# The FFN's down projection in whole chunks over borrowed PSUM banks

## The chip, the cores and the metric

One core of a Trainium2 chip runs the whole program in one launch. The metric is device time in microseconds (us), as the median of several executions. TensorE (PE) does the matmuls and PEld is its weight load; VectorE is DVE, ScalarE ACT, GpSimd POOL, and SyncE (SP) issues the DMAs. PSUM, where matmuls write, has eight banks of 512 fp32 columns for each of 128 partitions.

## The reference, cut to what matters

The program is one decoder layer for 1024 prompt tokens and 32 sample tokens together (T = 1056). The part that is changed runs twice in it, as FFN1 and FFN2, with different weights:

```python
f = (silu(u @ wg) * (u @ wu)) @ wd      # u: T x 1024, wg and wu: 1024 x 2816, wd: 2816 x 1024
h = h + 0.5 * rmsnorm(f) * post_gain    # the norm and the addition are done by the phase that follows
```

u is the normalised input. Between the two FFNs lie the input projection, attention over a prompt and over paged caches, a recurrent mixer and a merge. After FFN2 come a gated embedding and the last residual.

## The kernel before

All activations are kept transposed: 128 channels on the partitions, tokens along the free axis. The 1056 tokens are three blocks of TB = 352, so that a block fits a PSUM bank; the 1024 channels are KC = 8 chunks of 128. To keep fp32 accuracy every operand is split into a high part and a rest (`_hi`, `_lo`), and each product is three matmuls in a row, `mm3`: hi x hi, hi x lo, lo x hi, each with a weight load of its own.

`ffn_phase` walks over the 22 column blocks of the FFN's hidden dimension, two at a time, in steps s = 0 to 10; NS = 11. Step s computes four *up units* and then the down projection of the two hidden blocks that step s - 1 made:

- Units u = 0 and 2 are gate products into `ps_g` (three banks), u = 1 and 3 up products into `ps_u` (three banks). Each unit is 72 matmuls (3 blocks x 8 chunks x `mm3`), accumulated over the eight chunks of u.
- DVE reads the banks out: `gate_evac` (L562) and `up_evac` (L569), both times the norm's factor. ACT does silu (L502), DVE the product (L576), ACT rounds it to `hid_hi` (L505), DVE subtracts for `hid_lo` (L581).
- The down projection multiplies the two hidden blocks (units u = 4, 5 hold its weights) into all eight output chunks and adds to x. It runs in 24 tiles, n = 0 to 23, tile n being chunk n // 3 and token block n % 3. A tile is six matmuls into one of the two banks of `ps_d`, in turn; then `add_tile` on DVE (L588 a copy in the first step, L590 an addition of 352 columns afterwards) adds it into x. PE may begin tile n when tile n - 2 has been added:

```python
wait(pe, added, (s - 1) * 24 + (n - 1))
```

A last step s = NS has only a down projection. The order on each engine is written out by hand. In the DVE program the four operations that the next step needs (`up_evac`, `product` and `hidden_lo` of the second hidden block, and `split_lo` for the next step's unit 0) are put between the additions, one after each of tiles 0, 2, 4 and 6 (`between`).

Weights come by DMA as units of 512 KB into a ring of three slots, `raw[u % 3]`; ACT copies a unit to `w_hi` (L475, `split_hi`), DVE subtracts for `w_lo` (L479, `split_lo`). Slots 1 and 2 of a step's units 1 and 2 are used by units 4 and 5, so `split_hi` of unit 1 waits for the end of the previous down projection (`slot_free`). In step NS unit 4 is in slot 1, and its split waits for the end of step 10's down projection too.

Steps 0 to 2 are written out; steps 3 to 10 are four turns of a loop of two steps (on PE and SP; on ACT and DVE the loop covers 3 to 8). Step NS is written out. In it ACT squares each finished chunk of x for the next norm (`after.act_square`, L111), POOL adds up the squares of chunks 1 to 6 one after another (L118), and DVE adds those of chunk 7 last. Then the phase closes with a barrier, and the next phase begins with matmuls over that total (L257). `first_units` (units 0 and 1 of step 0) is the one place where PE goes over the three banks of a unit for each input chunk: three matmuls in a bank, then the next bank.

Of the kernel before, what the change touches and what calls it, by code (L numbers as in the profile page):

```python
# [14 lines left out]
P = 128  # L15
# [347 lines left out]
def ffn_phase(nc, env, name, x, g_col, wgu, wd, buf, x_src=None, old=None):  # L363
# [7 lines left out]
    with Phase(nc) as ctx:  # L371
# [17 lines left out]
        ps_d = ctx.enter_context(nc.psum_tensor(name + "_psd", [P, 2, 512], F32))  # L389
        nbanks = [ps_d[:, 0, :], ps_d[:, 1, :]]  # L390
# [4 lines left out]
        up_done, down_tile, added = sem("up_done"), sem("down_tile"), sem("added")  # L395
# [9 lines left out]

        def nth_in_slot(s, u):
            if u % 3 == 0:
                return s * 2 + (1 if u == 0 else 2)
# [38 lines left out]
        @block.sync  # L447
        def _(sp):
            def load(s, sv, u):

                wait(sp, lo_done, nth(s, u) - (1 if u == 0 and sv > 0 else 2 if sv == NS else 3))
                src = wgu[bass.ds(s * 4 + u, 1)] if u < 4 else wd[bass.ds(s * 2 + (u - 6), 1)]
                sp.dma_start(raw[:, u % 3, :], src.rearrange("a p n -> p (a n)")).then_inc(loaded[u % 3], 16)
# [12 lines left out]
            def step(s, sv):  # L466
                for u in units(s)[2 if sv == 0 else 0:]:
                    load(s, sv, u)

            steps(sp, step)  # L470

        def split_hi(act, s, u):
            act.wait_ge(loaded[u % 3], nth_in_slot(s, u) * 16)
            slot_free(act, s, u)
            act.activation(w_hi[:, u % 3, :], raw[:, u % 3, :], ACT.Copy).then_inc(hi_done, 1)  # L475

        def split_lo(dve, s, u):
            dve.wait_ge(hi_done, nth(s, u))
            dve.tensor_tensor(w_lo[:, u % 3, :], raw[:, u % 3, :], w_hi[:, u % 3, :],  # L479
                              ALU.subtract).then_inc(lo_done, 1)  # L480

        @block.scalar
        def _(act):
            if res is not None:
                for c in range(KC):
                    res_norm.act_square(act, x, c)
                res_norm.act_root(act, ps_d[:, 1, :])
                res_norm.act_rb(act, nbanks)
# [7 lines left out]
            norm.act_root(act, ps_d[:, 1, :])  # L496
            norm.act_rb(act, nbanks)

            def hidden(s, sv, j):
                k = s * 2 + j  # L500
                act.wait_ge(gate_out, k + 1)
                act.activation(gate, gate, ACT.Silu).then_inc(gate_silu, 1)  # L502
                act.wait_ge(prod_done, k + 1)
                wait(act, down_tile, (s - 1) * 24)
                act.activation(hid_hi[:, sv % 2, j, :], gate, ACT.Copy).then_inc(hid_hi_done, 1)  # L505

            def step(s, sv):
# [9 lines left out]
                if sv == NS:  # L517
                    for c in range(KC):
                        act.wait_ge(added, (s - 1) * 24 + NTB * (c + 1))
# [19 lines left out]
        def _(dve):  # L539
# [44 lines left out]
            def add_tile(s, sv, n):  # L584
                dve.wait_ge(down_tile, (s - 1) * 24 + (n + 1))
                a = x[:, n // NTB, (n % NTB) * TB:(n % NTB + 1) * TB]
                if sv == 1:
                    dve.tensor_copy(a, ps_d[:, n % 2, 0:TB]).then_inc(added, 1)  # L588
                else:
                    dve.tensor_tensor(a, a, ps_d[:, n % 2, 0:TB], ALU.add).then_inc(added, 1)  # L590

            def step(s, sv):
# [8 lines left out]
                if sv > 0:  # L601
                    split_lo(dve, s, 4)
# [6 lines left out]
                between = []  # L609
                if has_up:  # L610
                    gate_evac(s, 1)
                    between = [lambda: up_evac(s, 1), lambda: product(s, 1), lambda: hidden_lo(s, sv, 1)]
                    if not last_up:
                        between.insert(0 if sv == 0 else 3, lambda: split_lo(dve, s + 1, 0))
                if sv > 0:
                    wait(dve, added, (s - 1) * 24)
# [11 lines left out]
                for f in between:  # L628
                    f()
# [16 lines left out]
        def _(pe):  # L646
            if res is not None:
                for c in range(KC):
                    res_norm.pe_sum(pe, ps_d[:, 1, :], c)
                res_norm.pe_spread(pe, nbanks)  # L650

            def first_units():

                for c in range(KC):
                    pe.wait_ge(u_lo_ready, c + 1)
                    if c == KC - 1:
                        norm.pe_sum(pe, ps_d[:, 1, :], c)
# [9 lines left out]
                    if c < KC - 1:  # L667
                        norm.pe_sum(pe, ps_d[:, 1, :], c)
# [14 lines left out]
            def step(s, sv):  # L683
# [5 lines left out]
                if sv > 0:  # L689
                    if sv == 1:  # L690
                        pe.wait_ge(norm.rb_ready, 3)
                    pe.wait_ge(lo_done, nth(s, 5))
                    pe.wait_ge(hid_lo_done, s * 2)
                    par = (sv - 1) % 2
# [2405 lines left out]
```

## Time and profile before

| what | value |
|---|---|
| time, median of 3 runs | 3729.47 us (3724.98 to 3736.49) |
| span of the profiled execution, first to last instruction | 3731.6 us |
| PE busy | 3411.4 us (91%), 28749 matmuls |
| DVE, ACT, POOL busy | 1652.6 us (44%), 940.5 us (25%), 396.4 us (11%) |
| matmuls of the two down projections (`f_psd`, L79 to L81) | 3 x 1056, 350.8 + 342.1 + 341.8 us busy |
| additions of tiles (L590) | 480, 520 ns each |

For the profiled execution the profile gives its span alone; its time with what lies around the span is not listed apart from the three runs. Matmuls overlap: a matmul's listed duration (about 0.32 us) is twice the distance from one start to the next (about 0.16 us), so busy time of PE can't be summed to a time; start-to-start distances in the timeline can. The chain that ended last, as the page prints it, reaches back over less than 1% of the span, into the last phase only.

### The profile page before, as it was taken

The page shows a single profiled execution, that of the slowest core. Times are in us where ns is not written, and L with a number is a line of the kernel's source. Part 1 is how long each engine was busy: PE and PEld are TensorE (multiplying, and loading weights), DVE is VectorE, ACT ScalarE, POOL GpSimd, SP SyncE. Part 2 cuts the span into 40 slices and gives each one's busy share as a digit, 9 for nine tenths or more (in the row PEclk, how much of TensorE's full clock was granted, in tenths as well). Part 3 has the DMA queues.
Part 4 walks back from the last instruction along what each step waited for, and adds up shares of the span by engine and source line. Part 5 has one row for each costly group of instructions (what it writes and reads, how often), then busy time and mean ns, then how long its engine had stood idle before and what let it go on. Part 6 is the DMA issues. An engine that isn't in the chain of part 4 may idle for free. (4 is left out here: it accounts for less than half of the span.)

```text
span 3731.6 us, 69336 instructions
## 1 busy us (share of the span) xinstructions
PE 3411.4 (91%) x28749; PEld 3048.5 (82%) x28749; DVE 1652.6 (44%) x2947; ACT 940.5 (25%) x1651; POOL 396.4 (11%) x452
## 2 busy tenths in 40 slices
PE   7999999989999899989998888869979999999877
PEld 6999999978999735766665677759959999999866
DVE  3344334354222154434445777745053343343464
ACT  3111111122000103534443344433241111111231
POOL 0000000010000001013332343420010000000112
PEclk9999999989999898989998899979989999999988
DMA  2111011113222303017553010123031111111132
GB/s 106 35 57 46 34 52 46 40 52 134 91 91 91 130 14 116 9 57 237 192 195 105 18 32 26 20 99 118 29 135 46 51 40 45 51 40 46 38 128 100
DMA packets 118746, 279.25 MB, mean 75 GB/s; under 512 B 46036, under 2 KB 57108, under 8 KB 117940
## 3 DMA queue, kind: packets, MB, share of 16 engines
q1 hardware_dynamic: 100052, 199.87, 15.9%
q0 software_dynamic: 18432, 75.51, 5.8%
q8 instruction: 210, 3.44, 0.4%
q14 instruction: 52, 0.43, 0.0%
HBM read 231.41 MB, written 43.80 MB: 74 GB/s over the span
## 5 line engine op out<-in xcount | busy, mean ns | idle before, releaser
L79 PE MATMUL f_psg<-f_u_hi,f_w_hi 128*128 128x352 f32 x1056 | 347.7, 329 | 47.5 <-DVE f_u_lo L359 23.4
L590 DVE TENSOR_TENSOR c_x<-c_x,f_psd 128x352 f32<-128x352 f32 x480 | 246.4, 520 | 318.9 <-PE f_psd L81 318.9
L79 PE MATMUL f_psd<-f_hid_hi,f_w_hi 128*128 128x352 f32 x1056 | 350.8, 332 | 18.1 <-DVE c_x L590 9.7
L475 ACT ACTIVATE f_w_hi<-f_raw 128x1024 fp32r<-128x1024 f32 x132 | 136.8, 1054 | 912.0 <-PE f_psd L81 352.2
L81 PE MATMUL f_psg<-f_u_hi,f_w_lo 128*128 128x352 f32 x1056 | 342.9, 325 | 0.0
L80 PE MATMUL f_psg<-f_u_lo,f_w_hi 128*128 128x352 f32 x1056 | 342.8, 325 | 0.0
L80 PE MATMUL f_psd<-f_hid_lo,f_w_hi 128*128 128x352 f32 x1056 | 342.1, 324 | 0.0
L81 PE MATMUL f_psd<-f_hid_hi,f_w_lo 128*128 128x352 f32 x1056 | 341.8, 324 | 0.0
L79 PE MATMUL f_psu<-f_u_hi,f_w_hi 128*128 128x352 f32 x1056 | 341.2, 323 | 0.4 <-DVE f_w_lo L479 0.4
L80 PE MATMUL f_psu<-f_u_lo,f_w_hi 128*128 128x352 f32 x1056 | 338.9, 321 | 0.0
L81 PE MATMUL f_psu<-f_u_hi,f_w_lo 128*128 128x352 f32 x1056 | 338.6, 321 | 0.0
L479 DVE TENSOR_TENSOR f_w_lo<-f_raw,f_w_hi 128x1024 fp32r<-128x1024 f32 x132 | 161.6, 1238 | 361.2 <-ACT f_w_hi L475 361.2
L79 PE MATMUL in_ps<-in_u_hi,inw_hi 128*128 128x352 f32 x864 | 284.3, 329 | 12.3 <-DVE in_u_lo L359 8.9
L81 PE MATMUL in_ps<-in_u_hi,inw_lo 128*128 128x352 f32 x864 | 282.0, 326 | 0.0
L80 PE MATMUL in_ps<-in_u_lo,inw_hi 128*128 128x352 f32 x864 | 280.5, 325 | 0.0
L79 PEld LDWEIGHTS f_psg<-f_u_hi,f_w_hi 128*128 128x128 f32 x1056 | 201.7, 191 | 59.5 <-DVE f_u_lo L359 30.4
L79 PEld LDWEIGHTS f_psd<-f_hid_hi,f_w_hi 128*128 128x128 f32 x1056 | 200.0, 189 | 34.8 <-DVE c_x L590 20.1
L118 POOL TENSOR_TENSOR n_total<-n_total,n_sq 128x1056 f32<-128x1056 f32 x18 | 44.5, 2475 | 1688.7 <-ACT n_sq L111 1688.7
L80 PEld LDWEIGHTS f_psg<-f_u_lo,f_w_hi 128*128 128x128 f32 x1056 | 202.2, 191 | 0.0
L81 PEld LDWEIGHTS f_psg<-f_u_hi,f_w_lo 128*128 128x128 f32 x1056 | 201.6, 191 | 0.0
L80 PEld LDWEIGHTS f_psd<-f_hid_lo,f_w_hi 128*128 128x128 f32 x1056 | 200.5, 190 | 0.0
L81 PEld LDWEIGHTS f_psd<-f_hid_hi,f_w_lo 128*128 128x128 f32 x1056 | 200.2, 190 | 0.0
(401 smaller groups left out, 7054.1 us busy)
## 6 DMA issues: line engine op xcount, KB each, us to landing
f_raw<-in_ffn_gu SPq DMA_DIRECT2D x88, 512.0 KB, 4.2
f_raw<-in_ffn_d SPq DMA_DIRECT2D x44, 512.0 KB, 3.9
proj<-in_out SPq DMA_DIRECT2D x36, 528.0 KB, 2.9
inw_raw<-in_w_in_units SPq DMA_DIRECT2D x36, 512.0 KB, 3.9
h<-c_x SPq DMA_DIRECT2D x24, 528.0 KB, 2.9
c_x<-proj SPq DMA_DIRECT2D x16, 528.0 KB, 4.5
mgw_raw<-in_merge_units SPq DMA_DIRECT2D x16, 512.0 KB, 4.8
plw_raw<-in_ple_units SPq DMA_DIRECT2D x8, 640.0 KB, 4.2
```

The costliest lines, as they stand in the source:

```text
L79: pe.matmul(out, w_hi, x_hi, start=start, stop=False)
L80: pe.matmul(out, w_hi, x_lo, start=False, stop=False)
L81: return pe.matmul(out, w_lo, x_hi, start=False, stop=stop)
L118: eng.tensor_tensor(total, total, self.buf.sq[:, c % 2, :], ALU.add).then_inc(self.added, 1)
L475: act.activation(w_hi[:, u % 3, :], raw[:, u % 3, :], ACT.Copy).then_inc(hi_done, 1)
L479: dve.tensor_tensor(w_lo[:, u % 3, :], raw[:, u % 3, :], w_hi[:, u % 3, :], ALU.subtract).then_inc(lo_done, 1)
L590: dve.tensor_tensor(a, a, ps_d[:, n % 2, 0:TB], ALU.add).then_inc(added, 1)
```

## The change

The down projection's unit becomes a whole chunk d (0 to 7) of all 1056 tokens over three banks. Even chunks use `ps_g`, odd ones `ps_u`. One DVE instruction adds 1056 columns from three banks (`add_chunk`). The two banks that `ps_d` had stay, for the norms (`ps_n`). PE waits before chunk d for the addition of chunk d - 2, before chunk 0 for the last gate evacuation of this step, before chunk 1 for the last up evacuation. Units 0 and 1 of the next step wait for the additions of chunks 6 and 7. On DVE `up_evac` and `product` stand before the first addition, `hidden_lo` after chunk 0's, the next step's `split_lo` after chunk 1's. In step NS unit 4 goes to slot 0, which is free after step 10's up units, and the chunks run in pairs: first half (unit 4) of both, then second half (unit 5) of both.

```diff
+        def slot(s, u):
+            return 0 if is_last(s) and u == 4 else u % 3
...
         def slot_free(eng, s, u):
-            if u == 0:
+            if u == 0 or is_last(s) and u == 4:
                 wait(eng, up_done, s * 4)
-            elif u in (1, 2):
-                wait(eng, down_tile, (s - 1) * 24)
-            elif isinstance(s, int) and s == NS:
-                wait(eng, down_tile, (s - 1) * 24)
+            elif u in (1, 2) or is_last(s):
+                wait(eng, down_done, (s - 1) * KC)
...
-            def add_tile(s, sv, n):
-                dve.wait_ge(down_tile, (s - 1) * 24 + (n + 1))
-                a = x[:, n // NTB, (n % NTB) * TB:(n % NTB + 1) * TB]
+            def add_chunk(s, sv, d):
+                dve.wait_ge(down_done, (s - 1) * KC + (d + 1))
+                a, part = x[:, d, :].rearrange("p (b t) -> p b t", b=NTB), down_banks[d % 2][:, :, 0:TB]
                 if sv == 1:
-                    dve.tensor_copy(a, ps_d[:, n % 2, 0:TB]).then_inc(added, 1)
+                    dve.tensor_copy(a, part).then_inc(added, 1)
                 else:
-                    dve.tensor_tensor(a, a, ps_d[:, n % 2, 0:TB], ALU.add).then_inc(added, 1)
...
-                    for n in range(24):
-                        add_tile(s, sv, n)
-                        if n % 2 == 0 and between:
-                            between.pop(0)()
+                    for d in range(KC):
+                        add_chunk(s, sv, d)
+                        if has_up and d == 0:
+                            hidden_lo(s, sv, 1)
+                        if has_up and d == 1:
+                            split_lo(dve, s + 1, 4 if last_up else 0)
...
             def up_unit(s, u):
...
+                if u < 2:
+                    wait(pe, added, (s - 1) * KC + (u - 1))
...
-                    for n in range(24):
-                        d, b = n // NTB, n % NTB
-                        w, t = slice(d * P, (d + 1) * P), slice(b * TB, (b + 1) * TB)
-                        wait(pe, added, (s - 1) * 24 + (n - 1))
-                        for j in range(2):
-                            mm = mm3(pe, ps_d[:, n % 2, 0:TB], w_hi[:, 1 + j, w], w_lo[:, 1 + j, w],
-                                     hid_hi[:, par, j, t], hid_lo[:, par, j, t], j == 0, j == 1)
-                        mm.then_inc(down_tile, 1)
+                    def down(d, j):
+                        w, ps = slice(d * P, (d + 1) * P), down_banks[d % 2]
+                        for b in range(NTB):
+                            t = token_block(b)
+                            mm = mm3(pe, ps[:, b, 0:TB], w_hi[:, slot(sv, 4 + j), w], w_lo[:, slot(sv, 4 + j), w],
+                                     hid_hi[:, (sv - 1) % 2, j, t], hid_lo[:, (sv - 1) % 2, j, t], j == 0, j == 1)
+                        if j == 1:
+                            mm.then_inc(down_done, 1)
+
+                    for d in range(0, KC, 2):
+                        for k in range(2):
+                            wait(pe, added, (s - 1) * KC + (d + k - 1))
+                            if d == 0 and sv < NS:
+                                pe.wait_ge(up_out if k else gate_out, s * 2 + 2)
+                            down(d + k, 0)
+                            if sv < NS:
+                                down(d + k, 1)
+                        if sv == NS:
+                            if d == 0:
+                                pe.wait_ge(lo_done, nth(s, 5))
+                            for k in range(2):
+                                down(d + k, 1)
```

## Rows read from the trace of the kernel before

**Rows 1.** Spans and granted clock, by core.
```profile
core 0: 3731.6 us, clock 0.950
```

**Rows 2.** Windows, FFN1 then FFN2: length, busy by engine (instructions), PEclk, DMA share, GB/s.
```profile
52.00:820.00 768.00, 748.17 (x4608) 738.41 (x4608) 311.69 (x415) 117.59 (x113) 13.79 (x6) 0.99 0.13 43
2768.00:3533.00 765.00, 749.68 (x4608) 740.47 (x4608) 311.79 (x414) 117.80 (x114) 13.48 (x6) 0.99 0.13 43
```

**Rows 3.** Waits of weight loads, FFN1 then FFN2: releaser, us in total, times, longest.
```profile
PEld f_psd L79 <- DVE c_x L590: 10.1, 18, 0.6
PEld f_psg L79 <- issue: 8.6, 3, 3.0
...
PEld f_psd L79 <- DVE c_x L590: 10.0, 18, 0.6
PEld f_psg L79 <- issue: 8.1, 2, 4.5
```

**Rows 4.** Timeline of PE, step 2: start, duration, line, operation [idle before].
```profile
185.44 0.32 PE L79 MATMUL f_psu<-f_u_hi,f_w_hi 128*128 128x352 f32 x1
...
196.88 0.32 PE L79 MATMUL f_psd<-f_hid_hi,f_w_hi 128*128 128x352 f32 x1
...
199.60 0.32 PE L81 MATMUL f_psd<-f_hid_hi,f_w_lo 128*128 128x352 f32 x1
200.28 0.43 PE L79 MATMUL f_psd<-f_hid_hi,f_w_hi 128*128 128x352 f32 x1 [0.36 <-DVE c_x L590]
...
221.22 0.32 PE L79 MATMUL f_psg<-f_u_hi,f_w_hi 128*128 128x352 f32 x1
```

**Rows 5.** Timeline of DVE in the same down projection.
```profile
198.55 1.25 DVE L569 TENSOR_TENSOR n_sq<-f_psu,n_rb 128x1056 f32<-128x1056 f32 x1
...
200.57 1.25 DVE L576 TENSOR_TENSOR n_sq<-n_sq 128x1056 f32<-128x1056 f32 x1
...
202.98 1.26 DVE L581 TENSOR_TENSOR f_hid_lo<-n_sq,f_hid_hi 128x1056 fp32r<-128x1056 f32 x1
...
205.01 1.22 DVE L479 TENSOR_TENSOR f_w_lo<-f_raw,f_w_hi 128x1024 fp32r<-128x1024 f32 x1
```

**Rows 6.** Groups by form, DVE, whole span: busy, mean ns | idle before.
```profile
L590 DVE TENSOR_TENSOR c_x<-c_x,f_psd 128x352 f32<-128x352 f32 x480 | 246.4, 520 | 318.9 <-PE f_psd L81 318.9
...
L562 DVE TENSOR_TENSOR n_sq<-f_psg,n_rb 128x1056 f32<-128x1056 f32 x44 | 55.2, 1254 | 185.9 <-PE f_psg L81 185.9
```

**Rows 7.** Timeline of PE in first_units: first and last of nine matmuls, three banks.
```profile
44.37 0.32 PE L79 MATMUL f_psu<-f_u_hi,f_w_hi 128*128 128x352 f32 x1
...
45.65 0.32 PE L81 MATMUL f_psu<-f_u_hi,f_w_lo 128*128 128x352 f32 x1
```

**Rows 8.** Timeline of PE, end of step 10's and all of step NS's down projection, FFN1.
```profile
790.17 0.32 PE L81 MATMUL f_psd<-f_hid_hi,f_w_lo 128*128 128x352 f32 x1
794.09 0.66 PE L79 MATMUL f_psd<-f_hid_hi,f_w_hi 128*128 128x352 f32 x1 [3.60 <-DVE f_w_lo L479]
...
819.40 0.32 PE L81 MATMUL f_psd<-f_hid_hi,f_w_lo 128*128 128x352 f32 x1
```

**Rows 9.** Timelines of ACT, POOL and DVE at the end of step NS, FFN1.
```profile
817.45 1.09 ACT L111 ACTIVATE n_sq<-c_x 128x1056 f32<-128x1056 f32 x1 [1.78 <-DVE c_x L590]
...
818.61 2.44 POOL L118 TENSOR_TENSOR n_total<-n_total,n_sq 128x1056 f32<-128x1056 f32 x1 [0.39 <-ACT n_sq L111]
...
819.77 0.52 DVE L590 TENSOR_TENSOR c_x<-c_x,f_psd 128x352 f32<-128x352 f32 x1 [0.43 <-PE f_psd L81]
821.43 1.26 DVE L118 TENSOR_TENSOR n_total<-n_total,n_sq 128x1056 f32<-128x1056 f32 x1 [1.15 <-ACT n_sq L111]
```

**Rows 10.** Timeline of PE, first matmul after a loop turn: steps 5, 5 (FFN2), 9 (FFN2).
```profile
364.05 0.42 PE L79 MATMUL f_psg<-f_u_hi,f_w_hi 128*128 128x352 f32 x1 [2.60 <-DVE f_w_lo L479]
...
3077.82 0.32 PE L79 MATMUL f_psg<-f_u_hi,f_w_hi 128*128 128x352 f32 x1
...
3361.51 0.42 PE L79 MATMUL f_psg<-f_u_hi,f_w_hi 128*128 128x352 f32 x1 [3.32 <-DVE f_w_lo L479]
```

More of the change, by code:

```diff
@@ L388, in ffn_phase @@
         ps_u = ctx.enter_context(nc.psum_tensor(name + "_psu", [P, NTB, 512], F32))
-        ps_d = ctx.enter_context(nc.psum_tensor(name + "_psd", [P, 2, 512], F32))
-        nbanks = [ps_d[:, 0, :], ps_d[:, 1, :]]
+        ps_n = ctx.enter_context(nc.psum_tensor(name + "_psn", [P, 2, 512], F32))
+        nbanks = [ps_n[:, 0, :], ps_n[:, 1, :]]
+        down_banks = [ps_g, ps_u]
         loaded = [sem(f"loaded{i}") for i in range(3)]
@@ L394, in ffn_phase @@
         u_hi_ready, u_lo_ready = sem("u_hi_ready"), sem("u_lo_ready")
-        up_done, down_tile, added = sem("up_done"), sem("down_tile"), sem("added")
+        up_done, down_done, added = sem("up_done"), sem("down_done"), sem("added")
         gate_out, gate_silu, up_out = sem("gate_out"), sem("gate_silu"), sem("up_out")
@@ L404, in nth, with is_last @@
             return s * 6 + (u - 1)
+        def is_last(s):
+            return isinstance(s, int) and s == NS
+        def slot(s, u):
+            return 0 if is_last(s) and u == 4 else u % 3
         def nth_in_slot(s, u):
-            if u % 3 == 0:
-                return s * 2 + (1 if u == 0 else 2)
+            if slot(s, u) == 0:
+                return s * 2 + (1 if u == 0 or is_last(s) else 2)
             if isinstance(s, int) and s == 0:
@@ L452, in load @@
                 src = wgu[bass.ds(s * 4 + u, 1)] if u < 4 else wd[bass.ds(s * 2 + (u - 6), 1)]
-                sp.dma_start(raw[:, u % 3, :], src.rearrange("a p n -> p (a n)")).then_inc(loaded[u % 3], 16)
+                n = slot(sv, u)
+                sp.dma_start(raw[:, n, :], src.rearrange("a p n -> p (a n)")).then_inc(loaded[n], 16)
             if x_src is not None:
@@ L472, in split_hi @@
         def split_hi(act, s, u):
-            act.wait_ge(loaded[u % 3], nth_in_slot(s, u) * 16)
+            n = slot(s, u)
+            act.wait_ge(loaded[n], nth_in_slot(s, u) * 16)
             slot_free(act, s, u)
-            act.activation(w_hi[:, u % 3, :], raw[:, u % 3, :], ACT.Copy).then_inc(hi_done, 1)
+            act.activation(w_hi[:, n, :], raw[:, n, :], ACT.Copy).then_inc(hi_done, 1)
         def split_lo(dve, s, u):
+            n = slot(s, u)
             dve.wait_ge(hi_done, nth(s, u))
-            dve.tensor_tensor(w_lo[:, u % 3, :], raw[:, u % 3, :], w_hi[:, u % 3, :],
-                              ALU.subtract).then_inc(lo_done, 1)
+            dve.tensor_tensor(w_lo[:, n, :], raw[:, n, :], w_hi[:, n, :], ALU.subtract).then_inc(lo_done, 1)
         @block.scalar
@@ L495, in _ @@
                 norm.act_square(act, x, c)
-            norm.act_root(act, ps_d[:, 1, :])
+            norm.act_root(act, ps_n[:, 1, :])
             norm.act_rb(act, nbanks)
@@ L503, in hidden @@
                 act.wait_ge(prod_done, k + 1)
-                wait(act, down_tile, (s - 1) * 24)
+                wait(act, down_done, (s - 1) * KC)
                 act.activation(hid_hi[:, sv % 2, j, :], gate, ACT.Copy).then_inc(hid_hi_done, 1)
@@ L518, in step @@
                     for c in range(KC):
-                        act.wait_ge(added, (s - 1) * 24 + NTB * (c + 1))
+                        act.wait_ge(added, (s - 1) * KC + (c + 1))
                         act.wait_ge(hid_lo_done, s * 2)
@@ L582, in hidden_lo @@
                                   ALU.subtract).then_inc(hid_lo_done, 1)
-            def add_tile(s, sv, n):
-                dve.wait_ge(down_tile, (s - 1) * 24 + (n + 1))
-                a = x[:, n // NTB, (n % NTB) * TB:(n % NTB + 1) * TB]
+            def add_chunk(s, sv, d):
+                dve.wait_ge(down_done, (s - 1) * KC + (d + 1))
+                a, part = x[:, d, :].rearrange("p (b t) -> p b t", b=NTB), down_banks[d % 2][:, :, 0:TB]
                 if sv == 1:
-                    dve.tensor_copy(a, ps_d[:, n % 2, 0:TB]).then_inc(added, 1)
+                    dve.tensor_copy(a, part).then_inc(added, 1)
                 else:
-                    dve.tensor_tensor(a, a, ps_d[:, n % 2, 0:TB], ALU.add).then_inc(added, 1)
+                    dve.tensor_tensor(a, a, part, ALU.add).then_inc(added, 1)
             def step(s, sv):
@@ L600, in step @@
                     split_lo(dve, s, 3)
-                if sv > 0:
+                if 0 < sv < NS:
                     split_lo(dve, s, 4)
@@ L608, in step @@
                     split_lo(dve, s, 5)
-                between = []
                 if has_up:
                     gate_evac(s, 1)
[L612 to L616, printed above, removed]
+                    if sv == 0:
+                        split_lo(dve, s + 1, 0)
+                    up_evac(s, 1)
+                    product(s, 1)
+                if sv == 0:
+                    hidden_lo(s, sv, 1)
+                else:
+                    wait(dve, added, (s - 1) * KC)
                     if sv == 1:
@@ L621, in step @@
                             dve.wait_ge(res.stored, 16 * KC)
-                    for n in range(24):
-                        add_tile(s, sv, n)
-                        if n % 2 == 0 and between:
-                            between.pop(0)()
+                    for d in range(KC):
+                        add_chunk(s, sv, d)
+                        if has_up and d == 0:
+                            hidden_lo(s, sv, 1)
+                        if has_up and d == 1:
+                            split_lo(dve, s + 1, 4 if last_up else 0)
                     if sv == NS:
                         after.add(dve, [KC - 1])
-                for f in between:
-                    f()
             for s in range(LOOP_FROM):
```

11 lines of the change are left out of this document (5 added, 6 removed).

## The prediction

> **What bounds the kernel now.** I read the span first [rows 1], then windows laid over the two FFNs [rows 2]: in each of them (768 and 765 us) PE is busy for all but 15 to 20 us, at a granted clock of 0.99, with DVE at 41%, ACT at 15% and the DMA engines at 13%. So PE sets the time of both FFNs, which are 1533 of 3731.6 us, and only what PE loses can be won. Busy time hides those losses, since matmuls overlap; distances between starts show them. The 72 matmuls of an up unit take 196.88 - 185.44 = 11.44 us [rows 4], 0.159 us each, with no gap. A down projection has 144; at that pace it would take 22.9 us, and it takes 221.22 - 196.88 = 24.34 us [rows 4]. It loses 1.43 us.
>
> The waits say where [rows 3]: in each FFN the weight loads of the down projection stand 18 times for an addition, 10.1 and 10.0 us in all, two waits for each of the nine steps that add (the first step, which copies, has its own two). DVE's timeline shows why [rows 5]: between the short additions stand operations of 1.22 to 1.26 us. An addition (0.52 us [rows 6]) and one of those take 1.77 us, and PE needs a bank back every 6 x 0.159 = 0.95 us, with two banks. Twice in a step the pattern runs dry; PE's start goes from 199.60 to 200.28 the first time [rows 4].
>
> The other loss is at the end of each FFN [rows 8]. Step NS can't begin until two weight units have been split after step 10's last matmul: the start goes from 790.17 to 794.09, with 3.60 us of waiting for `f_w_lo`. And then the 144 matmuls need 819.40 + 0.16 - 794.09 = 25.47 us, 2.6 more than 22.9, because the first of them run slowly after the pause (0.66 us for the first instead of 0.32).
>
> **The change part by part.** *Steps 1 to 10.* The matmuls and weight loads are the same in number. A chunk is 18 matmuls, 2.86 us, and there are again two buffers, so an addition has a whole chunk's time. One read-out of 1056 columns from three banks takes 1.25 us (L562) [rows 6]; I take this for the addition too, whose other operand is x instead of the factor. Bounds: 1.2 (the read-out's row) and 3 x 0.52 = 1.56 (three of today's). I follow the start of a down projection, in us from its first matmul. `up_evac` 0.3 to 1.6; `product` to 2.8; chunk 0 is done at 2.9, its addition runs to 4.4; `hid_hi` on ACT has been made meanwhile, `hidden_lo` runs to 5.6. Chunk 2, which needs chunk 0's banks back, starts at 5.7: slack 1.3 us. Chunk 1 is done at 5.7, added by 7.2 while chunk 3 starts at 8.6: slack 1.4. `split_lo` runs to 8.4 and chunk 2's addition starts at 8.8, when it is ready. From there DVE needs 1.25 of each 2.86 us. Chunk 1's wait for `up_evac` ends at 1.6, it starts at 2.9. Unit 0 of the next step waits for chunk 6, added 1.4 us before; unit 1 starts 11.4 us later than chunk 7 ends. So both waits of a step go, and none comes. What was queued behind them on DVE (`split_lo` of units 1 and 2) waits for ACT's split at the end of the down projection anyway, and has unit 0's 11.4 us to hide in. The loads that SP issues keep their conditions, but for the last unit's slot.
>
> What is won: at most 1.43 x 20 = 28.6 us; the waits of the weight loads alone are 20.1 x 10 / 9 = 22, and at least what of them PE's starts show: 0.68 - 0.16 = 0.52 us where the longest such wait is 0.6, so 22 x 0.52 / 0.6 = 19. The rest of the 1.43 are small delays spread over 24 tiles, each with its wait, which mostly go as well: I take 1.3 x 20 = **26 us**.
>
> *Switching banks.* Three matmuls go into a bank and then into the next. That is how `first_units` runs: nine matmuls over three banks from 44.37 to 45.65 [rows 7], 0.160 us apart. Cost nothing. Against it stands a rule of the Trainium skill (TensorE: Matmul & The Clock Gate, A second HAM failure mode: psum-queue depth-cycling): a kernel that cycles through banks let PE pause between groups, and the clock went up and down. The trace shows no such pause at 0.160 us; by the rule the result would be the last rival below.
>
> *Step NS.* Unit 4 sits in slot 0, split during step 10's down projection (its `split_lo` comes after chunk 1's addition). PE goes on without a pause, at full clock. Chunk 1 of NS needs the last chunk of step 10 added: an addition starts 819.77 - 819.56 = 0.2 us after the last matmul's slot ends [rows 8, 9], so it is done at 1.5 us, and the first half of chunk 0 covers 9 x 0.159 = 1.43 us. A stall of 0.1, and 0.1 for restarting (0.43 against 0.32 at 200.28 [rows 4]). The same sum holds at each of the three later pairs, where the even chunk's addition has only nine matmuls to hide behind: 0.2 each. Unit 5's split (ACT with 1024 columns, below the 1.09 us for 1056 in [rows 9], then DVE 1.22 [rows 5], behind the addition that ends at 1.5) is done at 2.8 us; PE has matmuls until 3.1. So 22.9 + 0.8 = 23.7 us from step 10's last slot (790.33) to the end E of the last chunk; before, 819.56 - 790.33 = 29.2. Won 5.5 us.
>
> But the tail gets longer. Before, DVE's last sum starts at 821.43, E + 1.87 [rows 9]. Now chunk 6 ends only nine matmuls before chunk 7, at E - 1.43; its addition starts 0.2 later and takes 1.25, ACT squares it (1.09, POOL 1.16 after ACT's start [rows 9]), and POOL begins at E + 1.2, needs 2.45 [rows 9] and frees DVE at E + 3.7. POOL is free by then (chunk 5's sum ends at E + 0.4). The tail grows by 1.9 us, and what follows is behind the phase's barrier. Net 5.5 - 1.9 = 3.6 for FFN1, the same for FFN2: **7 us**. Bounds: 11 (no longer tail) and 4 (each pair 0.5 us instead of 0.2, and unit 5 late).
>
> Sum: 26 + 7 = 33 us off the span, 3731.6 to 3698. The span lies 2.1 us above the median of the runs, so in the measure of the runs **3696 us**, -0.9%; own range 3685 to 3707 (won 22 to 40, and a few us of spread, as the three runs show).
>
> **The rivals.**
>
> *The loops' turns change too.* In FFN1 PE stands at each of the three turns, 8.6 us, for nothing the profile names ("issue" [rows 3]); the 2.60 that the timeline puts down to `f_w_lo` [rows 10] is not real, since unit 0 was split during the down projection. In FFN2 it passes the first turn without a gap (3077.82 [rows 10]) and stands 3.32 us at the third (3361.51). The loop's body gets shorter by some waits and their register work, and its place in the program moves, so turns could go free or begin to cost. That they cost at all agrees with the Trainium skill (Runtime: NRT & Kernel Launch, Instruction fetch mechanics): a taken branch to a target outside the fetched window stalls; no row shows the window. All turns free: 8.6 + 3.6 = 12 us more won, 3684. The two free ones costing 3 to 4 us each: 3703. Chances 0.10 and 0.10.
>
> *The waits only move.* If DVE's chain at the start of the down projection ran 1.4 us later than in my list, PE would stall once or twice a step as now, and only the ends would gain: 3731.6 - 7 - 2.1 = 3722. For it: five operations in a row on DVE, with ACT's `hid_hi` in between. Against: slack of 1.3 us in durations that are all in rows. Chance 0.05.
>
> *Slower: the addition is too slow for two buffers.* Place: every chunk of every step. A chunk's banks come back in time while the addition takes less than 2.86 - 0.25 = 2.6 us. Above that each of 160 chunks pays the excess; at 2.8 us the 33 are used up, at 3.0 it is 160 x 0.4 = 64, less 33: 3760. For it: no row shows this addition over three banks. Against: the same read-out at 1.25 while PE writes the other three banks [rows 6]. Chance 0.02.
>
> *Slower: the clock falls in the down projections.* If the bank order made PE pause enough for its clock to go to the lower of its levels (1.2 instead of 2.4 GHz), 22 x 144 matmuls would take 0.159 us more: 504 us, less what is won, 4200. Against: [rows 7]. Chance 0.02.
>
> **How the numbers follow.** A change of 0.3% (11 us, 3718 to 3741) is about what can be told from none here. The forecast has 0.71 and lies with both loop cases (0.20) below 3718; the moved waits (0.05) lie within; the two slow cases have 0.04. So faster 0.91, same 0.05, slower 0.04. The range takes in the free turns below and the costly ones above, with the lesser gains of both parts: 3683 to 3710.
>
> **What would show it.** Right: in the changed trace a down projection of steps 1 to 10 takes 22.9 to 23.1 us from first matmul to the next unit's first, with no weight load waiting for an addition; the additions last 1.25 us; the pause before step NS is gone and its matmuls start at 0.16 us distance; in NS four short stalls; DVE's last sum starts 3.5 to 4 us after the last matmul. Wrong: waits for `f_psg` or `f_psu` additions in every step, an addition above 1.6 us, a granted clock below 0.99 in the FFN windows, or a gain at the ends that the longer tail eats up.

## The result and the profile after

The median went from 3724.98 to 3685.04 us (five executions of each on one chip, 3724.49 to 3736.49 and 3682.37 to 3691.05): 40 us less. The ratio of the times is 0.9886, with a 95% interval of 0.9871 to 0.9900, which is 37 to 48 us of 3725. Forecast were 33 us won. The profiled execution of the kernel after took 3684.04 us, 1.8 more than its span, so below I compare spans and stretches of spans. I read them in the order of the prediction: page, FFN windows, waits, then the timelines at the places that were forecast.

First the page's span and its row of TensorE, against [rows 1] and the table ahead of the prediction: PE has as many matmuls as before and is busy 3387.6 instead of 3411.4 us.

```profile
core 0: 3682.2 us, clock 0.953
...
PE 3387.6 (92%) x28749; PEld 3043.0 (83%) x28749; DVE 1608.5 (44%) x2595; ACT 941.0 (26%) x1651; POOL 395.1 (11%) x452
```

The windows over FFN1 and FFN2, here cut exactly from the first matmul of step 1's down projection to the first matmul of the next phase, in the columns of [rows 2]:

```profile
128.19:802.13 673.94, 665.79 (x4178) 663.78 (x4177) 268.73 (x220) 105.26 (x102) 14.74 (x6) 1.00 0.13 42
2814.77:3485.79 671.02, 664.96 (x4178) 663.83 (x4177) 268.75 (x220) 105.26 (x102) 14.74 (x6) 1.00 0.12 42
```

DVE has 220 instructions there, and the granted clock is 1.00, the upper of its two levels (2.4 GHz). The same two stretches of the profile before took 696.75 and 693.92 us, so both FFNs together give 45.7 of the 49.4 us between the two spans. Not all of that is the change: see the first experiment.

The waits of weight loads in FFN1, against [rows 3]:

```profile
PEld f_psg L79 <- issue: 7.9, 4, 4.6
PEld f_psg L79 <- DVE f_w_lo L487: 2.8, 1, 2.8
PEld f_psg L79 <- DVE c_x L597: 0.7, 3, 0.3
PEld f_psu L79 <- DVE c_x L597: 0.2, 1, 0.2
```

The 18 waits for additions, 10.1 us, are gone; four are left, 0.9 us in all, and they stand in step NS. The 4.6 and the 2.8 lie at the start of the first up units after the norm, which the change doesn't touch (the same window of the kernel before has them too). So "issue" at the three turns of the loop is 7.9 - 4.6 = 3.3 us, where it was 8.6.

A down projection of PE in step 2, against [rows 4]: its first matmul, the change from chunk 0's to chunk 1's banks, and the first matmul of the next unit.

```profile
196.86 0.32 PE L79 MATMUL f_psg<-f_hid_hi,f_w_hi 128*128 128x352 f32 x1
...
199.56 0.32 PE L81 MATMUL f_psg<-f_hid_hi,f_w_lo 128*128 128x352 f32 x1
199.72 0.32 PE L79 MATMUL f_psu<-f_hid_hi,f_w_hi 128*128 128x352 f32 x1
...
219.74 0.32 PE L79 MATMUL f_psg<-f_u_hi,f_w_hi 128*128 128x352 f32 x1
```

It takes 219.74 - 196.86 = 22.88 us, 0.159 us a matmul, and 0.16 between the chunks. In the other 17 of steps 1 to 9 it is 22.88 or 22.89 us from the first matmul to the last one's slot end.

DVE in the same down projection, against [rows 5]:

```profile
197.06 1.26 DVE L576 TENSOR_TENSOR n_sq<-f_psu,n_rb 128x1056 f32<-128x1056 f32 x1 [7.90 <-PE f_psu L81]
198.42 1.26 DVE L583 TENSOR_TENSOR n_sq<-n_sq 128x1056 f32<-128x1056 f32 x1
199.99 1.25 DVE L597 TENSOR_TENSOR c_x<-c_x,f_psg 128x1056 f32<-128x1056 f32 x1 [0.31 <-PE f_psg L81]
201.16 1.25 DVE L588 TENSOR_TENSOR f_hid_lo<-n_sq,f_hid_hi 128x1056 fp32r<-128x1056 f32 x1
202.78 1.25 DVE L597 TENSOR_TENSOR c_x<-c_x,f_psu 128x1056 f32<-128x1056 f32 x1 [0.37 <-PE f_psu L81]
203.95 1.22 DVE L487 TENSOR_TENSOR f_w_lo<-f_raw,f_w_hi 128x1024 fp32r<-128x1024 f32 x1
205.64 1.25 DVE L597 TENSOR_TENSOR c_x<-c_x,f_psg 128x1056 f32<-128x1056 f32 x1 [0.47 <-PE f_psg L81]
```

The order is the one worked out ahead. Chunk 0 is added by 201.24 and chunk 2 starts at 196.86 + 5.72 = 202.58: slack 1.34 us, forecast 1.3. DVE is idle before each addition, so it waits for PE and not PE for it. By form, over the whole span:

```profile
L597 DVE TENSOR_TENSOR c_x<-c_x,f_psg 128x1056 f32<-128x1056 f32 x80 | 100.4, 1255 | 95.0 <-PE f_psg L81 95.0
```

The addition takes 1255 ns, as the read-out of [rows 6] did; 160 of them (80 from each set of banks) replace 480 of 520.

PE in step NS of FFN1, against [rows 8]: the last matmul of step 10, the first of NS, the first change of half pairs, the last of NS, and the first of the next phase.

```profile
772.41 0.32 PE L81 MATMUL f_psu<-f_hid_hi,f_w_lo 128*128 128x352 f32 x1
772.57 0.32 PE L79 MATMUL f_psg<-f_hid_hi,f_w_hi 128*128 128x352 f32 x1
...
773.85 0.32 PE L81 MATMUL f_psg<-f_hid_hi,f_w_lo 128*128 128x352 f32 x1
774.08 0.43 PE L79 MATMUL f_psu<-f_hid_hi,f_w_hi 128*128 128x352 f32 x1
...
796.17 0.32 PE L81 MATMUL f_psu<-f_hid_hi,f_w_lo 128*128 128x352 f32 x1
802.13 0.81 PE L257 MATMUL in_psn<-n_total,c_ones 128*32 128x352 f32 x3 [5.64 <-PEq L62]
```

The pause of 3.92 us is gone. The last chunk ends at E = 796.17 + 0.16 = 796.33, 23.76 us after step 10's last slot (forecast 23.7, before 29.2). Behind E, against [rows 9], POOL's and DVE's sums:

```profile
797.55 2.41 POOL L118 TENSOR_TENSOR n_total<-n_total,n_sq 128x1056 f32<-128x1056 f32 x1 [0.85 <-ACT n_sq L111]
...
800.06 1.26 DVE L118 TENSOR_TENSOR n_total<-n_total,n_sq 128x1056 f32<-128x1056 f32 x1 [2.28 <-POOL n_total L118]
```

DVE's last sum starts at E + 3.73 (forecast 3.7). From the last matmul's start to the next phase's first it is 802.13 - 796.17 = 5.96 us instead of 4.10: 1.86 more, forecast 1.9.

PE at a turn of the loop, against [rows 10]: the last matmul of step 4 and the first of step 5, in FFN1 and then in FFN2.

```profile
356.91 0.32 PE L81 MATMUL f_psu<-f_hid_hi,f_w_lo 128*128 128x352 f32 x1
358.02 0.42 PE L79 MATMUL f_psg<-f_u_hi,f_w_hi 128*128 128x352 f32 x1 [0.78 <-issue]
...
3043.49 0.32 PE L81 MATMUL f_psu<-f_hid_hi,f_w_lo 128*128 128x352 f32 x1
3043.64 0.32 PE L79 MATMUL f_psg<-f_u_hi,f_w_hi 128*128 128x352 f32 x1
```

PE loses 358.02 - 356.91 - 0.16 = 0.95 us here, and 1.10 and 0.96 at the other two turns of FFN1; before it was 2.76, 2.84 and 2.67. In FFN2 it loses nothing at any turn. The prediction counted no change here, and it is the part that the experiments had to explain.

### The profile page after: what moved, and what is told of

The parts are those of the page before. It is cut to its first block and busy times, and to the rows that moved or that the text cites. A ratio compares the mean times of both kernels' runs of the same rounds, so it can differ in the third digit from the quotient of the medians.

```text
span 3682.2 us, 68574 instructions
## 1 busy us (share of the span) xinstructions
PE 3387.6 (92%) x28749; PEld 3043.0 (83%) x28749; DVE 1608.5 (44%) x2595; ACT 941.0 (26%) x1651; POOL 395.1 (11%) x452
## 5 line engine op out<-in xcount | busy, mean ns | idle before, releaser
L79 PEld LDWEIGHTS f_psu<-f_u_hi,f_w_hi 128*128 128x128 f32 x1056 | 199.2, 189 | 0.8 <-DVE f_w_lo L487 0.8
L80 PEld LDWEIGHTS f_psu<-f_u_lo,f_w_hi 128*128 128x128 f32 x1056 | 199.4, 189 | 0.0
L81 PEld LDWEIGHTS f_psu<-f_u_hi,f_w_lo 128*128 128x128 f32 x1056 | 198.7, 188 | 0.0
L865 DVE TENSOR_TENSOR in_out<-in_ps,n_rb 128x1056 f32<-128x1056 f32 x36 | 45.3, 1258 | 318.5 <-PE in_ps L81 315.6
L79 PEld LDWEIGHTS in_ps<-in_u_hi,inw_hi 128*128 128x128 f32 x864 | 164.9, 191 | 18.7 <-DVE in_u_lo L359 12.6
L79 PE MATMUL f_psg<-f_hid_hi,f_w_hi 128*128 128x352 f32 x528 | 171.1, 324 | 0.0
L79 PE MATMUL f_psu<-f_hid_hi,f_w_hi 128*128 128x352 f32 x528 | 170.7, 323 | 0.0
```

The lines of the kernel that those rows point to most:

```text
L79: pe.matmul(out, w_hi, x_hi, start=start, stop=False)
L80: pe.matmul(out, w_hi, x_lo, start=False, stop=False)
L81: return pe.matmul(out, w_lo, x_hi, start=False, stop=stop)
L865: dve.tensor_tensor(out[:, k, :].rearrange("p (b t) -> p b t", b=NTB), ps[:, k, :, 0:TB], buf.rb[:, :].rearrange("p (b t) -> p b t", b=NTB ...
```

## The experiments

Four questions: how much of the difference is the change and how much is the spread of executions; what sets the cost of a turn; which part of the change carries the 1.38 us of a down projection; and what the new order of step NS is worth. A turn's loss is always the distance between the matmuls on either side, less 0.16. For the turns there were three theories: **L**, the length of the loop's body (it got shorter); **P**, its place in the program (it moved); **Q**, the last wait before the turn at which PE's instruction stream really has to stand (a late wait, below). Before, such a wait stands ahead of a down projection's last tile, one or two us before the turn; after, none does.

**e0: the kernel before, unchanged, once more.**

> The kernel before, profiled a second time, to see which of its losses come in every execution. All theories: ten down projections per FFN at 24.2 to 24.4 us and the pause of 3.8 us before step NS. If the stalls at the loop's turns belong to the program, FFN1 shows three of 2.7 to 2.9 us between the last matmul's slot and the next unit, FFN2 none at its first two turns; if they are accidents of one execution, their number changes. The sample attention phase, which was 7 us shorter in the profile of the changed kernel, should be short here too if it only varies from one execution to the next (span then about 3724), and long again (3731) if the change shortens it.

3722.88 us, span 3721.1. The turns of FFN1 lose 2.90, 2.66 and 2.85 us, those of FFN2 nothing. PE around the first turn:

```profile
360.82 0.32 PE L81 MATMUL f_psd<-f_hid_hi,f_w_lo 128*128 128x352 f32 x1
363.88 0.42 PE L79 MATMUL f_psg<-f_u_hi,f_w_hi 128*128 128x352 f32 x1 [2.73 <-DVE f_w_lo L479]
```

and windows just behind that turn, in the columns of [rows 2], then both FFNs:

```profile
364.00:376.00 12.00, 12.00 (x66) 12.00 (x67) 0.63 (x1) 0.00 (x0) 0.00 (x0) 0.86 0.29 90
...
126.53:826.40 699.87, 679.11 (x4178) 669.54 (x4176) 290.10 (x396) 105.15 (x102) 14.81 (x6) 0.99 0.12 41
2839.27:3527.00 687.73, 674.43 (x4180) 665.73 (x4180) 290.14 (x397) 105.25 (x102) 14.81 (x6) 1.00 0.12 41
```

So FFN1's turns cost by the program, and the third turn of FFN2 [rows 10] was an accident of one execution. After two of the three stalls the granted clock fell to a mean of 0.86 for some 12 us (part of them at the lower level, 1.2 GHz), and the four up units behind took 47.5 instead of 45.9 us; in the first profile they took 45.9 behind a stall of 2.76, and 47.5 behind the one stall in FFN2. The FFN stretches add up to 1387.60 us here and 1344.96 after: 42.6 us less. And the sample attention phase, whose program is the same, took 404.1 us from its first to its last matmul into `sa_ps_t` in the first profile, 399.3 here and 397.0 after (395.6 to 408.3 in the experiments): that is spread. Its 7.1 us are more than the 3.7 that the FFN stretches leave of the 49.4; what lies ahead of FFN1's stretch and behind FFN2's took 3.6 longer.

**e1: the kernel after, with a late wait put back** ahead of a down projection's last six matmuls (for chunk 6's addition, which unit 0 of the next step asks for anyway).

```diff
+if sv < NS and (d, j, b) == (KC - 1, 1, 1):
+    wait(pe, added, (s - 1) * KC + (KC - 1))
 t = token_block(b)
```

> The changed kernel with one wait more: before the last six matmuls but three of chunk 7 (second half, second token block) PE waits for the addition of chunk 6, which by the trace is over 0.4 us earlier, so no matmul is late for it. Theory Q (a turn costs a fixed time to get the loop's head again, and matmuls queued behind PE's last late wait hide part of it): FFN1's three turns cost 2.2 to 2.8 us instead of 1.0. Theory L (the loop's body is shorter by 28 instructions and that makes a turn cheaper) and theory P (the loop's place in the program decides): they stay at 0.9 to 1.2. FFN2's turns stay free by all three.

3690.92 us. The turns of FFN1 lose 2.65, 2.45 and 2.51 us, those of FFN2 nothing; down projections stay at 22.88. PE at the first turn of FFN1:

```profile
355.73 0.32 PE L81 MATMUL f_psu<-f_hid_hi,f_w_lo 128*128 128x352 f32 x1
358.54 0.42 PE L79 MATMUL f_psg<-f_u_hi,f_w_hi 128*128 128x352 f32 x1 [2.49 <-DVE f_w_lo L487]
```

and DVE's addition that the new wait is for:

```profile
353.22 1.26 DVE L597 TENSOR_TENSOR c_x<-c_x,f_psg 128x1056 f32<-128x1056 f32 x1 [1.61 <-PE f_psg L81]
```

It ends at 354.48, some 1.4 us before the projection does (355.89), and the matmuls behind the wait were not late. One wait that delays no matmul brings 1.4 to 1.7 us a turn back. That is Q's number; L (body unchanged but for one wait) and P gave none. The names at the stall mislead, as in [rows 10]: `f_w_lo` is put down for 2.49 us, though the unit it means had been split long before.

**e2: the body as long as before.** Twenty-eight more PE instructions per two steps, all waits that are long met, far from the turn (two waits of the source become one instruction: the trace has 1794 between two turns, as before, and 1766 in the kernel after).

```diff
+if u == 2 and not isinstance(s, int):
+    for _ in range(28):
+        pe.wait_ge(lo_done, 1)
```

> The changed kernel with 28 instructions more in the loop's body on PE, so that it is as long as before the change: per step 28 waits that have long been met, ahead of unit 2, far from the turn. Theory L (the length of the body): FFN1's turns cost 2.7 to 2.9 us again. Theories Q (the last late wait) and P (place): they stay at 0.9 to 1.2 us. In FFN2 the third turn may cost again, as before the change, if the place of the loop's end decides, since it ends within three instructions of where it did.

3688.57 us. FFN1 loses 1.29, 1.27 and 1.37, FFN2 now 1.01, 1.55 and 1.47. PE at the first turn of FFN1 and of FFN2:

```profile
357.01 0.42 PE L79 MATMUL f_psg<-f_u_hi,f_w_hi 128*128 128x352 f32 x1 [1.13 <-issue]
...
3045.62 0.42 PE L79 MATMUL f_psg<-f_u_hi,f_w_hi 128*128 128x352 f32 x1 [0.84 <-issue]
```

L, as the cause of 2.7 to 2.9, falls. But FFN2's turns were free and now cost, so length or place decides whether a turn costs at all.

**e3: the body moved.** 164 more PE instructions (328 waits of the source) ahead of FFN1's first units.

```diff
+for _ in range(328 if name == "f1" else 0):
+    pe.wait_ge(loaded[0], 16)
```

> The changed kernel with 164 instructions more on PE ahead of FFN1's loop (waits that have been met, before the first matmul, while PE waits for its input): both loops keep their length and lie 164 instructions later. FFN1's loop then ends at the place within a block of 256 instructions where FFN2's ended, and FFN2's 164 further. Theory P (place decides whether the loop's head is fetched again): FFN1's three turns become free, FFN2's cost 1 us each or more. Theories Q and L alone: FFN1's stay at 1.0 us and FFN2's free. The 164 instructions themselves may cost up to some us before the first matmul.

3696.68 us, of which some 14 are the added instructions (the first matmul of FFN1 comes at 28.1 instead of 14.1 us). FFN1 loses 0.99, 1.32 and 0.94: P expected these free, and was wrong. FFN2 loses 1.43, 0.99 and 1.39, as P said. The first matmul behind FFN2's first turn:

```profile
3055.82 0.42 PE L79 MATMUL f_psg<-f_u_hi,f_w_hi 128*128 128x352 f32 x1 [1.27 <-issue]
```

Place decides for FFN2 whether a turn costs, though not alone, as the third turn in the first profile shows; what the rule is, and why FFN1 pays in every run with the loop, these runs leave open. How much it costs is 0.9 to 1.6 us without a late wait and 2.4 to 2.9 with one (3.5 in that third turn).

**e4: step NS as before,** all the rest as after: both units split behind step 10's projection, whole chunks.

```diff
-return 0 if is_last(s) and u == 4 else u % 3
+return u % 3
...
-if 0 < sv < NS:
+if sv > 0:
     split_lo(dve, s, 4)
...
 down(d + k, 0)
-if sv < NS:
-    down(d + k, 1)
-if sv == NS:
-    if d == 0:
-        pe.wait_ge(lo_done, nth(s, 5))
-    for k in range(2):
-        down(d + k, 1)
+down(d + k, 1)
```

> The changed kernel with step NS as before the change: unit 4 in slot 1 again, so that both of its weight units are split after step 10's last matmul, and whole chunks one after another. If the two ends are worth what the prediction said: PE pauses 3.7 to 3.9 us before step NS, runs slowly after it (25.3 to 25.5 us for the 144 matmuls), and the tail from the last matmul's slot to the next phase's first is shorter again by about 1.1 us per FFN (chunk 6 ends a whole chunk before chunk 7, but the last addition takes 1.25 us instead of 0.52): 4.6 to 4.8 us in FFN1. Net 4 us more per FFN than the changed kernel. Rival: the ends are worth nothing, since the longer tail takes it back: no difference.

3687.03 us. PE at the end of step 10, at the start and end of NS, and in the next phase:

```profile
771.77 0.32 PE L81 MATMUL f_psu<-f_hid_hi,f_w_lo 128*128 128x352 f32 x1
775.71 0.56 PE L79 MATMUL f_psg<-f_hid_hi,f_w_hi 128*128 128x352 f32 x1 [3.62 <-DVE f_w_lo L487]
...
800.25 0.32 PE L81 MATMUL f_psu<-f_hid_hi,f_w_lo 128*128 128x352 f32 x1
805.07 0.81 PE L257 MATMUL in_psn<-n_total,c_ones 128*32 128x352 f32 x3 [4.50 <-PEq L62]
```

The pause is back (3.94 us from start to start). From the start of step 10's projection to E it is 51.36 us and from E to the next phase 4.66; after, 46.64 and 5.80. That is 3.58 us more, and 3.59 in FFN2. The whole time differs by only 2.0 from the median after; 7 us in two stretches is seen in the stretches, and one execution's total can't show it beside a phase that spreads by 12.

**e5: many small additions, six banks.** Additions of 352 columns with a wait per block, as before, but over the six banks of after. If the wide addition carries the gain, it goes; if the number of banks does, it stays.

```diff
-dve.wait_ge(down_done, (s - 1) * KC + (d + 1))
+for b in range(NTB):
+    dve.wait_ge(down_done, (s - 1) * 24 + (d * NTB + b + 1))
...
+if j == 0:
+    wait(pe, added, (s - 1) * 24 + (d * NTB + b - 5))
```

> The changed kernel with additions per token block as before the change: 24 additions of 352 columns and 24 waits on PE in each down projection, over the same six banks, each bank given back for itself. Theory B (the two further buffers' worth of banks carries the gain in the steps, not the single addition): the down projection takes 22.9 us, as in the changed kernel. Rival A (the small delays come with each tile's wait and addition, whatever the banks): 23.2 to 23.5 us, some 0.4 us a step or 8 us in all. By both the tail after step NS is 0.7 us shorter than the changed kernel's, as the last addition takes 0.52 us. FFN1's turns of the loop: about 1.0 to 1.4 us by theory Q (no wait near the turn is met late), 2.8 by the length of the body, which is that of before again.

3688.46 us. PE in step 2, first matmul of the projection and of the next unit:

```profile
196.44 0.32 PE L79 MATMUL f_psg<-f_hid_hi,f_w_hi 128*128 128x352 f32 x1
...
219.32 0.32 PE L79 MATMUL f_psg<-f_u_hi,f_w_hi 128*128 128x352 f32 x1
```

and DVE there, three additions to a row:

```profile
199.18 1.38 DVE L598 TENSOR_TENSOR c_x<-c_x,f_psg 128x352 f32<-128x352 f32 x3
```

Again 22.88. The banks carry the gain, together with the order on DVE, which this run keeps from the kernel after; the single wide addition carries nothing of it. Three additions back to back take 1.38 us, not 3 x 0.52, and the wide one 1.25: merging saves DVE 0.13 us a chunk, on an engine that isn't late. Step NS also loses its four short stalls here (its 144 matmuls take 22.91 us instead of 23.76), and the tail behind E is 0.7 us shorter: together 1.6 us less in FFN1. The turns of FFN2 lose 1.05, 1.22 and 1.01, those of FFN1 0.95, 1.32 and 0.93: here no late wait stands near the turn either.

**e6: in NS only the first pair of chunks in halves,** so that the last two chunks end one after the other.

```diff
-if sv < NS:
+if sv < NS or d > 0:
     down(d + k, 1)
-if sv == NS:
-    if d == 0:
-        pe.wait_ge(lo_done, nth(s, 5))
+if sv == NS and d == 0:
+    pe.wait_ge(lo_done, nth(s, 5))
     for k in range(2):
```

> The changed kernel with only the first two chunks of step NS in halves; from chunk 2 on the second unit has been split, so each chunk runs whole. Expected: the stalls of about 0.2 us at the three later pairs go, 23.9 us for the 144 matmuls become 23.3, and chunk 6 ends 2.9 instead of 1.4 us before chunk 7, so POOL's last sum no longer holds up DVE's: the tail is about 1.1 us shorter. 1.5 to 1.9 us less per FFN, 3 to 4 us in all. Rival: the tail is set by the last chunk's own chain (addition, square, sum) and stays within 0.3 us.

3677.01 us. PE's last matmul of FFN1 and the next phase's first:

```profile
796.43 0.32 PE L81 MATMUL f_psu<-f_hid_hi,f_w_lo 128*128 128x352 f32 x1
801.26 0.77 PE L257 MATMUL in_psn<-n_total,c_ones 128*32 128x352 f32 x3 [4.50 <-PEq L62]
```

The tail behind E is 4.67 us instead of 5.80, the two projections 46.32 instead of 46.64: 1.45 less in FFN1, and 1.59 in FFN2. The longer tail was made by the pairs, as the prediction had it.

**e7, e8, e9: three kernels in one series,** beside the kernel before on a second chip: the kernel after unchanged; e5's and e6's edits together; and the same with PE's loop written out.

```diff
-steps(pe, step)
+for s in range(NS + 1):
+    step(s, s)
```

> The changed kernel once more, for the comparison with the two that follow on one chip and for a second count: 38 to 43 us below the kernel before, FFN1's turns of the loop 0.9 to 1.3 us each, FFN2's free.

> Per-block additions over six banks and halves only for the first two chunks of step NS, together. Down projections 22.9 us; step NS without stalls (22.9 us for its 144 matmuls) and a tail of 3.9 to 4.1 us in FFN1 instead of 5.8. 2.7 us less per FFN than the changed kernel, 5.4 in all; FFN2's turns of the loop may cost 1.0 to 1.2 us each, as they did with the per-block additions, which gives 3 us back. Net 2 to 5 us below the changed kernel. Rival: no difference to tell, within 0.1%.

> The kernel of the run before with PE's steps all written out: no loop and no turns. By theory Q the stalls after steps 4, 6 and 8 go in both FFNs: against the changed kernel 3 us less in FFN1 and none in FFN2, with the ends 8 to 9 us in all. Rival: a longer program has to be fetched too, and the stalls come back at other places or the pace of 0.159 us a matmul falls.

| kernel | median us (executions) | ratio to before, 95% interval | both FFN stretches, us |
|---|---|---|---|
| before | 3729.06 (7) | | |
| e7, after | 3681.9 (4) | 0.9877 (0.9854 to 0.9900) | 1345.2 |
| e8 | 3681.7 (4) | 0.9876 (0.9854 to 0.9899) | 1343.8 |
| e9 | 3680.65 (4) | 0.9867 (0.9843 to 0.9890) | 1335.9 |

The windows of e9's two FFNs:

```profile
127.33:795.00 667.67, 663.92 (x4177) 663.64 (x4177) 285.28 (x396) 105.26 (x102) 14.79 (x6) 1.00 0.13 42
2816.49:3484.70 668.21, 663.98 (x4181) 663.73 (x4182) 285.30 (x397) 105.27 (x102) 14.80 (x6) 1.00 0.13 42
```

and PE where the loop turned before, end of step 4 and start of step 5:

```profile
356.05 0.32 PE L81 MATMUL f_psu<-f_hid_hi,f_w_lo 128*128 128x352 f32 x1
356.20 0.32 PE L79 MATMUL f_psg<-f_u_hi,f_w_hi 128*128 128x352 f32 x1
```

In e8 the last two projections with their tail take 49.71 and 50.16 us instead of 52.44 and 53.03, and FFN2's turns (0.97, 1.49 and 1.40) take most of that back. Written out, no stall is left in either FFN, and the FFN stretches are 9.1 us shorter than in the profile after, as expected of them. In the whole time neither e8 nor e9 can be told from e7: the intervals overlap almost wholly, and the sample attention phase of e9's profiled execution took 408.3 us, 11 more than in the profile after. So these are gains in the stretch that they touch, and no total is claimed for them. e7 repeats the result: 47 us by medians, and 1345.2 us in the FFNs.

**What the traces show at the turn itself.** The loop's branch is a row of PE's instruction stream (PEldq, at the line of the loop: L433 before, L438 after). Each line gives its duration in ns (shortest, median and longest of one) and its start: the first turn of FFN1 before, of FFN1 after, of FFN2 after, and of FFN1 in e1.

```profile
L433 PEldq COMPARE_BRANCH  x1: 3520/3520/3520, 360.2 to 360.2; - x1
...
L438 PEldq COMPARE_BRANCH  x1: 3300/3300/3300, 354.3 to 354.3; - x1
...
L438 PEldq COMPARE_BRANCH  x1: 216/216/216, 3040.9 to 3040.9; - x1
...
L438 PEldq COMPARE_BRANCH  x1: 3500/3500/3500, 354.6 to 354.6; - x1
```

A branch that costs takes 3.3 to 3.9 us (4.2 in the third turn of FFN2 in the first profile) in every run, with a late wait or without; a free one takes 0.2. What differs is how far ahead of the matmuls PE's stream gets to it. Without a late wait the branch starts 2.74 us before the slot of the last matmul ends, in e1 1.24 us and in the kernel before 1.03. The matmuls issued by then run on meanwhile and hide that much of it. Branch, less this lead, plus the 0.3 to 0.45 us from the branch's end to the next matmul is the loss at every turn that costs: 3.30 - 2.74 + 0.39 = 0.95 after, 3.50 - 1.24 + 0.39 = 2.65 in e1, 3.52 - 1.04 + 0.28 = 2.76 before. So theory Q holds, with its reason. In every long branch a packet of the DMA queue that the profile calls "q8 instruction" starts 0.9 to 1.5 us after the branch does; beside the branches of 0.2 us there is none.

## Where the prediction held, and the step that failed

| term, us | forecast | measured | from |
|---|---|---|---|
| down projections, steps 1 to 10 | 26 | 27.6 | 20 x (24.26 mean, 24.21 to 24.37, less 22.88) |
| step NS and its tail, both FFNs | 7 | 6.3 | e0 to after: 3.64 + 2.64 |
| turns of the loops | 0 | 5.4 | e0's 8.41 less after's 3.01 |
| slow clock behind two turns | 0 | 3.3 | e0; the up units behind them |
| sum | 33 | 42.6 | the FFN stretches, e0 to after: 42.6 |

The measured column rests on one execution of before, in which two of three turns were followed by a slow stretch; in the first profile it was one of four, and from that profile the four terms are 27.6, 7.4, 8.7 and 1.9, together 45.7. The interval's 37 to 48 hold both sums; the forecast's 33 lies below that interval. Of the 11 us by which 3685 lies under the forecast time of 3696, 4.5 are spread and no mechanism: the kernel before had a median of 3729.47 us when the forecast was made and 3724.98 beside the kernel after.

*Steps 1 to 10* was right in mechanism and slightly mis-sized. No weight load waits for an addition there, the addition takes 1255 ns and the slack is 1.34 us. "Which mostly go as well: I take 1.3" was too careful: all 1.38 us go. e5, with its 24 waits a projection, also takes 22.88, so the small delays didn't come from the number of waits. It adds what the prediction didn't separate: it is the six banks, with the order on DVE that goes with them, and not the width.

*Switching banks* cost nothing: 22.88 / 144 = 0.159 us, clock 1.00. The rule on bank cycling that the prediction set against it from the Trainium skill (TensorE: Matmul & The Clock Gate, A second HAM failure mode: psum-queue depth-cycling) was not put to the test, since no run makes PE pause between groups of three.

*Step NS* came out term by term: 23.76 us to E (23.7), four short stalls, the longer tail 1.86 (1.9), net 29.23 - 23.76 - 1.86 = 3.61 in FFN1 (3.6). In FFN2 it is 3.74 against the first profile and 2.64 against e0, where the matmuls behind the pause took 24.63 us instead of 25.74. e4's 3.58 and 3.59 are near it, but e4 is not quite the step of before: its tail is 0.7 us longer, with the wide last addition, and its matmuls behind the pause took 0.8 us less in FFN1. e6 shows that the tail's growth comes from the halves of the last pair.

*The turns* are the step that failed: the sum put them at nothing, and they gave 5.4 us against e0 (8.7 against the first profile, whose third turn of FFN2 was an accident), and the slow clock behind some of them 3.3 (1.9). The rival "The loops' turns change too" was there, with a chance of 0.10 either way, but it knew only two outcomes, free or 3 to 4 us, set by length or place of the body. Nor is it so that the profile names nothing for the stall: the branch of 3.52 us stood in the trace of the kernel before. The waits that the change takes away stood, among other places, about one us ahead of the turn. e1 shows that such a wait alone raises FFN1's turns from about 1.0 to 2.5 us, by cutting the branch's lead from 2.74 to 1.24 us; e2 and e3 show that length and place don't, but only decide in FFN2 whether the branch is long at all. The change left the branch as long as it was and raised its lead from 1.03 to 2.74 us, which at three turns is 5.1 of the 5.4 us. On the branch itself the Trainium skill (Runtime: NRT & Kernel Launch, Instruction fetch mechanics) has a taken branch whose target is outside the fetched window wait for a fetch of it, and says that kernels therefore prefer full unrolling; e9 agrees, with no stall at a turn at all.

*The slower rivals* and *The waits only move* did not come about: 1.34 us of slack, an addition of 1.25 us against the 2.6 at which it would have decided, and no fallen clock.

Open stay two things: by which rule the branch is short in FFN2 and never in FFN1, and why the clock follows one stall of 2.7 to 2.9 us and not the next.

## What to carry to other kernels

Count buffers in time: what the engine that fills buffers (here PE) does on one of two must last longer than the operation that empties the other plus the longest thing that the emptying engine puts in between; here that was 2.86 against 2.5 us, where 0.95 against 1.77 had stalled, and the buffers were banks that another stage had left idle. When an edit removes waits, look where the last of them stood: ahead of a loop's turn a wait can cost even if nothing is late behind it, because it keeps the instruction stream from getting to the branch early (here a lead of 1.2 instead of 2.7 us). And where the end of a stage is reordered to start sooner, follow its last item to the end of what depends on it; two chunks that end together lengthen the tail.

## What the runs showed of the hardware that was not expected

- A turn of PE's loop lost 0.9 to 1.6 us without a late wait shortly before it, 2.4 to 2.9 with one, and nothing at some places of the program; in the straight-line version nothing at all. The branch took 3.3 to 3.9 us where it cost and 0.2 where it was free, and PE's stream reached it at most 2.74 us ahead of the last matmul's slot end.
- After two of e0's three stalls of 2.7 to 2.9 us the granted clock was 0.86 over 12 us, 1.6 us lost; after FFN1's three stalls of the same length in the first profile of before the clock stayed at 1.00, and the next four up units took 45.9 to 46.1 us against 45.8 elsewhere.
- Three additions of 352 columns in a row take 1.38 us, though one alone is listed with 0.52; one over three banks takes 1.25.
